# Around the routed experts of a two-block network: first transposes inside a gate tile, later stores, other PSUM banks, a token group sooner, means placed anew

### Which function is being tuned?

```python
merged = gates[:, :, 0] * y_pool + gates[:, :, 1] * y_conv + gates[:, :, 2] * y_mla
y = matmul(merged, w_out)
h = layer_norm(ALPHA * h + y, ln1_g, ln1_b)
e = matmul(p, ple_proj) * sigmoid(matmul(h, ple_gate))
m = moe_ffn(h, ...)      # 16 experts, top 2; per block of 128 slots:
                         #   gate, up = split(matmul(xb, w_up[e]), 2)
                         #   matmul(silu(gate) * up, w_down[e])
h = layer_norm(ALPHA * h + m + e, ln2_g, ln2_b)
```

### What does the change do?

1. The last output tile's wait on the merged chunks is split: VectorE signals before its last merge as well, and the first tile of `out_tiles` waits for the last chunk only at its last matmul.
2. The transposes of the first block's tokens run inside gate tile 5, after its sixth chunk, and the waits on the gate tiles ahead of the experts are split.
3. The experts' products use the banks turned by one (`ebank`). The four tiles behind the experts wait for one bank each, and no longer for all four ahead of the first.
4. ScalarE issues the store of a block one block later, behind the copy of the next block's transposed activations.
5. VectorE makes the second token group ahead of `ple(4)` and `ple(5)`. The means and mean squares of both halves are computed some matmuls later.

```diff
+        def ebank(t):
+            return bank[(t + 1) % 4]
...
             def tile(..., width=S, within=None, late=None):
+                    if late and k == len(rhs) - 1:
+                        pe.wait_ge(*late)
                     mm = pe.matmul(mbank(t)[:, 0:width], w, r, ...)
-                    if within and k == 7:
-                        within()
+                    if within and k == within[0]:
+                        within[1]()
...
             pe.wait_ge(merged, 2)
-            out_tiles("ln1", [MG[:, k] for k in range(C8)], "gates")
+            out_tiles("ln1", [MG[:, k] for k in range(C8)], "gates", late=(merged, 3))
...
-            for m in range(4, 6):
-                tile(pg_tile(m), Xr)
...
-                    mm = pe.matmul(bank[t % 4][:, :], w_, ERING[:, at:at + S], ...)
+                    mm = pe.matmul(ebank(t)[:, :], w_, ERING[:, at:at + S], ...)
...
-            for m in range(2, 6):
+            def first_transposes():
+                for n in range(6, C8):
+                    a_read(pe, A0["xtok1"] + n)
+                a_read(pe, A0["count"])
+                a_read(pe, A0["slots"])
+                x_transposes(0)
+            tile(pg_tile(4), Xr)
+            tile(pg_tile(5), Xr, within=(5, first_transposes))
+            for m in (2, 3, 4):
                 m_read(pe, pg_tile(m))
-            for n in range(6, C8):
-                a_read(pe, A0["xtok1"] + n)
-            a_read(pe, A0["count"])
-            a_read(pe, A0["slots"])
-            x_transposes(0)
             up(0, 0)
+            m_read(pe, pg_tile(5))
             x_transposes(1)
...
-            for n in range(4):
-                em_read(pe, down_tile(LAST, True) - 2 + n, rounds)
             pe.wait_ge(p_loaded, 16)
             for m in range(4):
+                em_read(pe, down_tile(LAST, True) - 2 + (m + 2) % 4, rounds)
                 tile(pp_tile(m), [PLE[:, k] for k in range(2)])
...
-                        if between and j == 0 and k == 3:
+                        if between and j == 0 and k == 6:
                             between()
                     mm.then_inc(m_full, 1)
-                    if h and j == 1:
+                    if h and j == 2:
                         half_mean_square("ln2", 0)
...
-            seven_products("s_in", "ln2", {(1, 3): lambda: half_mean("ln2", 1),
-                                            (2, 3): lambda: half_mean_square("ln2", 1)})
+            seven_products("s_in", "ln2", {(2, 0): lambda: half_mean("ln2", 1),
+                                            (3, 0): lambda: half_mean_square("ln2", 1)})
...
+            def send(b, i=None, last=False):
+                t = down_tile(b, last)
+                em_read(act, t, i)
+                em_read(act, t + 1, i)
+                dst = y_slots[b] if i is None else y_slots[...]
+                act.dma_start(dst, YO[:, b % 2]).then_inc(yo_sent[b % 2], 16)
             def finish(b, i=None, last=False):
                 t = actt_tile(b)
                 ea_ready(act, t, i)
                 act.activation(ACTT, abank(t)[:, :], ACT.Copy).then_inc(e_aout[t % 4], 1)
+                if b:
+                    send(b - 1, i)
                 t = down_tile(b, last)
                 if b >= 2:
                     act.wait_ge(yo_sent[b % 2], lin(i, 16, 16 * (b // 2)))
                 em_ready(act, t, i)
-                act.activation(YO[:, b % 2, 0:S], bank[t % 4][:, :], ACT.Copy)...
-                em_read(act, t, i)
-                em_read(act, t + 1, i)
-                dst = y_slots[b] if i is None else y_slots[...]
-                act.dma_start(dst, YO[:, b % 2]).then_inc(yo_sent[b % 2], 16)
+                act.activation(YO[:, b % 2, 0:S], ebank(t)[:, :], ACT.Copy)...
...
             finish(LAST, rounds, True)
+            send(LAST, rounds, True)
...
             merge(22)
+            sync()
+            dve.engine_nop().then_inc(merged, 1)
             merge(23)
             sync()
             dve.engine_nop().then_inc(merged, 1)
...
             token_outputs(0)
+            token_outputs(1)
             ple(4)
             ple(5)
-            token_outputs(1)
```

More of the change, by code:

```diff
@@ L587, in signal, with tile @@
                     st["pending"] = False
-            def tile(t, rhs, i=None, per_t=0, per_s=0, norm=None, ready=None, width=S, within=None):
+            def tile(t, rhs, i=None, per_t=0, per_s=0, norm=None, ready=None, width=S, within=None, late=None):
                 if t >= 4:
@@ L693, in last_tiles, with out_tiles @@
                             st_tile_free(pe, free, m - 4)
-                        between = (lambda: r_stats(name, 0)) if h == 1 and m == 4 else None
+                        between = (7, lambda: r_stats(name, 0)) if h == 1 and m == 4 else None
                         tile(r_tile(name, m, h), [r[:, HALF[h]] for r in rhs], width=H, within=between)
-            def out_tiles(name, rhs, free=None, ready=None, begin=None):
+            def out_tiles(name, rhs, free=None, ready=None, begin=None, late=None):
                 for m in range(4):
@@ L703, in out_tiles @@
                     else:
-                        tile(r_tile(name, m, 0), rhs, ready=ready if m == 0 else None)
+                        tile(r_tile(name, m, 0), rhs, ready=ready if m == 0 else None,
+                             late=late if m == 0 else None)
                     if m == 1:
@@ L1063, in wide @@
                     at = (slab % ES) * SLAB * P + (k % 2) * S
-                    mm = pe.matmul(bank[t % 4][:, :], w_, ERING[:, at:at + S], start=(k == 0), stop=(k == len(lhs) - 1))
+                    mm = pe.matmul(ebank(t)[:, :], w_, ERING[:, at:at + S], start=(k == 0), stop=(k == len(lhs) - 1))
                     if k % 2 == 0 and slab > 0:
@@ L1659, in silu @@
                 em_ready(act, t, i)
-                act.activation(SGB, bank[t % 4][:, :], ACT.Silu).then_inc(e_mout[t % 4], 1)
+                act.activation(SGB, ebank(t)[:, :], ACT.Silu).then_inc(e_mout[t % 4], 1)
+            def send(b, i=None, last=False):
+                t = down_tile(b, last)
+                em_read(act, t, i)
+                em_read(act, t + 1, i)
+                dst = y_slots[b] if i is None else y_slots[bass.ds(i * 2 + b, 1)].rearrange("o p d -> p (o d)")
+                act.dma_start(dst, YO[:, b % 2]).then_inc(yo_sent[b % 2], 16)
             def finish(b, i=None, last=False):
@@ L1671, in finish @@
                 em_ready(act, t, i)
-                act.activation(YO[:, b % 2, 0:S], bank[t % 4][:, :], ACT.Copy).then_inc(e_mout[t % 4], 1)
-                em_read(act, t, i)
-                em_read(act, t + 1, i)
-                dst = y_slots[b] if i is None else y_slots[bass.ds(i * 2 + b, 1)].rearrange("o p d -> p (o d)")
-                act.dma_start(dst, YO[:, b % 2]).then_inc(yo_sent[b % 2], 16)
+                act.activation(YO[:, b % 2, 0:S], ebank(t)[:, :], ACT.Copy).then_inc(e_mout[t % 4], 1)
             silu(0)
@@ L2594, in product @@
                     ea_ready(dve, actt_tile(b - 1), i)
-                dve.tensor_tensor(ACTB, bank[t % 4][:, :], SGB, ALU.mult).then_inc(e_mout[t % 4], 1)
+                dve.tensor_tensor(ACTB, ebank(t)[:, :], SGB, ALU.mult).then_inc(e_mout[t % 4], 1)
             def half_out(b, i=None, last=False):
@@ L2601, in half_out @@
                 em_ready(dve, t, i)
-                dve.tensor_copy(YO[:, b % 2, S:D], bank[t % 4][:, :]).then_inc(e_mout[t % 4], 1)
+                dve.tensor_copy(YO[:, b % 2, S:D], ebank(t)[:, :]).then_inc(e_mout[t % 4], 1)
             def block_of_slots(b, i=None):
```

### What does the profiler show before the change?

How to read it: one execution, slowest core, us unless ns; L and a number is a source line. 1 busy time by engine, 2 the same in 40 slices (tenths; PEclk the granted TensorE clock), 3 DMA queues, 4 the chain that set the end, 5 groups by cost and what they waited for, 6 DMA issues and landing times.

```text
span 2576.5 us, 31115 instructions
## 1 busy us (share of the span) xinstructions
PE 2521.8 (98%) x10560; PEld 1876.2 (73%) x10560; DVE 1344.4 (52%) x2465; ACT 603.5 (23%) x1364; POOL 84.7 (3%) x117
## 2 busy tenths in 40 slices
PE   7999999999999999999999999999999999999998
PEld 6856767684444457888746888888885658888886
DVE  6786553341111127647285777753361757777633
ACT  3244112120000003213232322210231623222112
POOL 0010000000000010000030000000000100000000
PEclk9999999999999999999999999999999999999999
DMA  3214222247999952222212222223322012222233
GB/s 141 82 67 179 90 74 82 91 167 285 362 333 335 337 201 69 83 91 82 72 51 91 82 90 86 85 90 131 106 90 75 9 57 98 82 90 90 85 119 122
DMA packets 90382, 319.01 MB, mean 124 GB/s; under 512 B 9584, under 2 KB 13680, under 8 KB 90256
## 3 DMA queue, kind: packets, MB, share of 16 engines
q1 hardware_dynamic: 81408, 284.37, 31.1%
q10 hardware_dynamic: 5152, 19.92, 1.9%
q0 software_dynamic: 3728, 13.44, 1.6%
HBM read 295.61 MB, written 22.02 MB: 123 GB/s over the span
## 4 chain that ended last, share of the span: by engine, by line
PE 93%; DVE 4%; issue 1%; ACT 1%; DMA 0%; ACTq 0%; DVEq 0%
PE bank L871 44%; PE bank L600 13%; PE bank L1064 13%; PE bank L843 4%; PE bank L979 3%; PE bank L723 2%; PE bank L745 2%; PE bank L772 1%; PE bank L1339 1%; PE bank L1327 1%; PE bank L1209 1%; PE bank L755 1%; DVE R L2830 1%; PE bank L634 1%; PE bank L1076 1%
## 5 line engine op out<-in xcount | busy, mean ns | idle before, releaser
L871 PE MATMUL bank<-SQ,arena 128*128 128x256 f32 x2040 | 468.1, 379 | 0.0
L871 PEld LDWEIGHTS bank<-SQ,arena 128*128 128x128 f32 x2040 | 387.5, 190 | 52.8 <-DVE arena L1991 0.2
L1064 PE MATMUL bank<-arena 128*128 128x512 f32 x768 | 336.1, 597 | 3.0 <-ACT arena L1666 1.9
L871 PE MATMUL bank<-X,ring 128*128 128x256 f32 x1360 | 322.5, 379 | 0.0
L600 PE MATMUL bank<-arena,ring 128*128 128x256 f32 (+1 forms) x1280 | 319.7, 411 | 2.6 <-DVEq L2450 1.6
L600 PEld LDWEIGHTS bank<-arena,ring 128*128 128x128 f32 x1280 | 243.0, 190 | 78.2 <-issue 47.5
L871 PEld LDWEIGHTS bank<-X,ring 128*128 128x128 f32 x1360 | 258.2, 190 | 42.6 <-issue 8.4
L1064 PEld LDWEIGHTS bank<-arena 128*128 128x128 f32 x768 | 145.7, 192 | 180.7 <-issue 180.7
L2013 DVE TENSOR_TENSOR bank<-bank,arena 128x256 f32<-128x256 f32 x97 | 41.9, 432 | 242.2 <-ACT bank L1533 241.9
L871 PE MATMUL bank<-SQ,ring 128*128 128x256 f32 x680 | 160.8, 379 | 1.2 <-DVE R L2018 0.9
L871 PE MATMUL bank<-X,arena 128*128 128x256 f32 x680 | 160.7, 379 | 0.0
(11 more groups left out here) (367 smaller groups left out, 2952.1 us busy)
## 6 DMA issues: line engine op xcount, KB each, us to landing
ring<-w_stream SPq DMA_DIRECT2D x338, 512.0 KB, 3.2
arena<-w_stream SPq DMA_DIRECT2D x192, 512.0 KB, 5.6
y_slots<-X ACTq DMA_DIRECT2D x1, 9216.0 KB, 26.1
y_slots<-arena ACTq DMA_DIRECT2D x16, 512.0 KB, 6.8
X<-x_t SPq DMA_DIRECT2D x2, 1024.0 KB, 7.3
x_tok<-arena ACTq DMA_DIRECT2D x1, 2048.0 KB, 6.6
out_t<-X SPq DMA_DIRECT2D x16, 128.0 KB, 2.2
part<-params SPq DMA_DIRECT2D x1, 824.0 KB, 10.4
```

Of the source, the lines that this page charges most:

```text
L871: mm = pe.matmul(out, w(n), v(k), start=start and n == 0, stop=n == len(chunk_pairs(p)) - 1, skip_group_check=not start)
L1064: mm = pe.matmul(bank[t % 4][:, :], w_, ERING[:, at:at + S], start=(k == 0), stop=(k == len(lhs) - 1))
```

### What were the times without the change?

| | |
|---|---|
| median of 3 runs | 2577.13 us (2576.78 to 2577.73) |
| profiled execution | 2578.36 us, span 2576.5 us |
| TensorE (PE) busy | 2521.8 us, 98% |
| VectorE, ScalarE busy | 52%, 23% |
| the chain that ended last | PE 93%, VectorE (DVE) 4%, issue 1%, ScalarE (ACT) 1% |
| granted TensorE clock, whole span | 0.995 of full speed |
| granted clock, 583 to 600 us, 600 to 900 us, 930 to 944 us | 0.90, 1.00, 0.88 |

### What did the forecast say?

TensorE, busy 98% of the span, was taken as the bound, so only its idle gaps and slow stretches could be won. 1.3 + 3.75 + 2.0 + 0.85 + 3.5 = 11.4 us, from 2577.1; predicted 2566.5, range 2562.5 to 2572.0.

### Did it help?

Run time stayed within half a per cent, down by 0.16%.

The median fell from 2577.02 us (20 runs beside it) to 2571.28 us (20 runs). The ratio after to before, over the runs, is 0.9984, with a 95% interval of 0.9978 to 0.9990: 4.1 us less, between 2.6 and 5.7. The medians lie 5.7 us apart; the runs of both kernels fall into a shorter and a longer group, so a median depends on how many fall into each. The forecast was 2566.5. The profiled execution took 2569.98 us, its span is 2567.8 us and its granted clock 0.996. It is the shortest of its 20 runs, and the profiled execution of the kernel before (2578.36 us) was longer than any of the 20 beside it, so the two traces lie further apart than the runs as a whole.

The account below looks back on a forecast made before the run.

Parts of the forecast that it names:

- a gain of 3.5: Behind the experts: earlier second token group removes waits of 1.38 and 1.70, later second mean removes 1.20, about 0.8 given back.
- Merged chunk waited for alone: Ahead of the experts: first output tile waits for the last chunk only, behind seven matmuls; saves about 1.3 of 1.6 us.
- First expert, its transposes moved inside a gate tile: At the first expert: waits of 0.95 and 1.10 and 1.7 us of slow clock all go; 3.75 us.
- Last expert, the copy ahead of the store and one bank waited for: Last expert: wait 1.89 falls to about 0.8, part of 1.7 slow matmuls goes, 2.0; other banks nearly remove 1.04, 0.85.
- The second token group sooner takes away the waits of 1.38 and 1.70: Behind the experts: doing that group sooner removes the 1.38 wait and, through the sum brought forward, 1.70 before the mean.
- The later second mean removes 1.20 and gives back 0.8: Behind the experts: the later mean removes a 1.20 us wait, but normalised columns come later than products want, returning about 0.8.
- The slow clock turning up in another stretch: Strongest way to lose: slow clock stays or moves, later means make normalisation the limit, 6 us eaten, 2579 us; slower 0.03.

### Why the change gave less than was forecast

**The main cause.** The stage behind the last expert gave back 2.88 us where a gain of 3.5 had been forecast. There the time hangs on a chain of transfers: last store, gathers back to tokens, token groups on VectorE, transposes, mean. The change lets TensorE begin its next tile 1.04 us sooner. That frees a slab of the weight ring sooner, so a 512 KB slab load is issued 0.11 us behind the last store instead of 1.38, and the next one between the second and third gather instead of with the fourth. Store to first gather grew from 3.69 to 5.06 us, and the fourth gather, on which the token transposes wait, took 7.61 us from issue to landing, the longest piece of the chain from the store to the mean.

With both loads held back until the store and the first four gathers had landed, and nothing else altered, the fourth gather landed after 5.25 us, and the stretch from the last down product to the second block's interleaved products fell from 84.60 to 80.31 us. Of these 4.29 us, 2.60 are the chain of transfers and 1.69 a slow clock behind the mean, which this execution did not have. The kernel took 2568.2 us instead of 2571.3 (ratio to the kernel before 0.9967, against 0.9984; the intervals, 0.9955 to 0.9980 and 0.9978 to 0.9990, overlap slightly, so the claim rests on the traces). With only the wait for all four banks put back, TensorE starts that tile 1.07 us later, both loads come late again, the first 1.42 us behind the store, and the stretch is 81.81 us, the time 2568.5. So one piece of the change, which won its wait of 1.04 us, made the whole stretch longer: by 2.8 us in these traces, by 1.1 without the slow clock.

The loads are not the whole miss. Between the 3.5 forecast for this stage and the 2.88 given back lie 6.4 us: 2.6 are the loads, 1.7 the slow clock, and 2.1 did not come even with both loads held. There, from the tile behind the experts to the second block's first product, it is 36.90 us against 38.32 before: 1.42 won where the two waits of 1.38 and 1.70 were to go. The mean still waits 1.09, and the second block's first product waits 0.88 for a bank that VectorE reads only behind the first half's normalisation. The remaining 0.4 is the second mean, below.

The Trainium skill, on the page "DMA: Bandwidth & Descriptors", section "Issuing engines are not separate DMA queues", says that transfers started by ScalarE, SyncE or GpSimd run in the end on the same 16 DMA engines and interleave. The traces agree: ScalarE's store landed after 4.24 us beside SyncE's load, and after 2.99 with that load held back.

Point by point, by the two profiled executions:

- **Merged chunk waited for alone: forecast 1.3, won 1.68.** Right. The wait of 1.6 us is gone altogether.
- **First expert, its transposes moved inside a gate tile: forecast 3.75, won 4.16.** Right. Two chunks of the gate tile cover the transposes' way through VectorE, both waits go, and the slow clock behind them too: the first product fell from 8.80 to 7.03 us.
- **Last expert, the copy ahead of the store and one bank waited for: forecast 2.0 and 0.85, together 2.85; won 4.04.** Right in mechanism, too small in size. The wait went from 1.89 to 0.76 us, the 1.04 ahead of the next tile went, and the whole slow clock went, not a part: 7.13 us for 16 records that took 8.82.
- **The second token group sooner takes away the waits of 1.38 and 1.70: this step failed.** They are 1.49 and 1.98 us. It took VectorE's order of work for what sets those waits. In the kernel before it was: the second group stood behind sums that waited 3.63 us for a tile of TensorE. But the step left out the transfers that the group waits for too. After the change VectorE did begin the group ahead of its other work, but it sat idle 3.8 us for the second gather and 0.4 for the fourth, and the four additions that it used to make meanwhile now stand behind the gathers, on the chain to the mean. With the token group and all means in their old places the kernel took 2571.1 us, about the same as with them moved, and the first mean came at nearly the same time behind the last down product (32.97 and 32.82 us).
- **The later second mean removes 1.20 and gives back 0.8: the second number failed.** It gives back all of it. From the second block's first product to its first interleaved tile it is 36.44 us before, after, and with these two means alone in their old places. The normalisation of that half ends when it ends; the wait stands ahead of the mean or ahead of the columns.
- **The slow clock turning up in another stretch** was named as the way to lose. It did so in the profiled execution: over 960 to 966 us the granted clock was 0.72, and the 26 matmul records from the mean on took 7.37 us instead of 5.68. In front of it TensorE had waited 1.49 us, worked 1.97 on transposes and 3.19 on products, and waited 1.98. With the second half's means alone in their old places it was there again, and with the token group and all means in theirs it fell on the transposes. It was not seen in the four executions in which a load was held or the wait for four banks was back. But one of these had waits of 1.15 and 1.98 us, and so what brings the clock down here is not settled.

The measured median lies within the forecast's range of 2562.5 to 2572.0, but this stage went the other way than forecast; 2.0 us won beyond the forecast in the other stages made up for a part of it.

**Why the runs show less than the traces.** The stretches that the change touches are 7.0 us shorter in the traces; the ratio of the runs makes it 4.1 (2.6 to 5.7). The runs of the changed kernel fall into 13 from 2570.0 to 2571.5 us and 7 from 2573.8 to 2576.9; those of the kernel before into 5 from 2573.3 to 2573.5 and 15 from 2576.6 to 2578.3. So the shorter groups lie some 3 us apart. The one trace of the kernel before is of a long run, and does not show which stretch was some 4 us shorter in five others. For the changed kernel the traces show one place where executions differ by so much: the router's narrow products and transposes among the first gate tiles. The same 32 transposes there, in the change and in the kernel with both loads held:

```profile
546.40 3.69 PE L1022 MATMUL bank<-cstt,X 128*128 128x128 f32 x32
```
```profile
548.87 6.14 PE L1027 MATMUL bank<-cstt,X 128*128 128x128 f32 x32
```

The held loads come some 390 us later and cannot reach there. From the first norm tile to the second half's first gate tile it is 27.81 us before, 27.82 after, and 32.78 in that execution, with a granted clock of 0.83 from 520 to 560 us (0.96 before and after). Of the six variants of the changed kernel, which differ from it only behind the experts, five have 32.8 us there and one 29.5. Whether the change makes this longer slow stretch more frequent stays open: there is one trace of the kernel before.

### What carries over to other kernels?

When waits are taken from the engine that bounds a kernel, ask what its earlier start releases: here a ring slab became free, and its load ran into the one store and the gathers that the next stage hangs on. Ahead of moving work on an engine, see whether its input is there: where a transfer landed last, the new order of work was worth about 0.6 us, and a mean moved along a chain that is the limit only moved the wait. A wait that looks idle can be what keeps two transfers apart, so the stage behind it belongs into the sum.

### What was not expected of the hardware?

- A slab load issued with a 512 KB store, instead of 1.4 us or more behind it, lengthened the way from store to first gather from 3.7 to between 4.8 and 6.0 us in four traces (5.06, 4.81, 5.01, 6.01), and the store itself landed after 4.0 to 5.2 us; in the four with the load 1.4 us or more behind it, that way was 3.66 to 3.81, and the store landed after 2.8 to 3.0.
- At the experts' two ends, waits of 0.95 and 1.10 us around 1.06 us of transposes, and one of 1.89 us behind transposes, were each followed by a slow clock that cost TensorE about 1.7 us more (8.80 and 8.82 us instead of 7.03 and 7.13 for 16 records; granted clock 0.51 from 936 to 939 us). With the first two waits gone and the third at 0.76 us, this came back in full. Waits of 1.38 and 1.70 us behind the experts had no slow clock behind them in the kernel before.
- The same work took 27.8 and 32.8 us in executions of kernels that are alike up to there, in a stretch where TensorE is busy throughout, with the granted clock at 0.96 and 0.83 from 520 to 560 us.
